# Inverting the 16x16 diagonal blocks of the delta rule's triangular systems on GpSimd instead of TensorE

## The chip, the cores and the metric

One core of one Trainium2 chip runs one launch. The time is the device time of that launch in microseconds, median of several runs. In texts and rows PE is TensorE, DVE is VectorE, ACT is ScalarE, POOL is GpSimd and SP is SyncE, which only issues DMAs here.

## What is computed

Two layers over 256 tokens of width 1024. In each layer the tokens are normalised, projected, mixed by three kinds of heads (6 gated delta rule, 6 dilated windows, 4 stick-breaking), projected back and added. A dense FFN (layer 0) or a mixture of 8 experts, 2 per token (layer 1), and a gated embedding follow. The change touches the delta-rule heads:

```python
q = l2_normalize(to_heads(q)); k = l2_normalize(to_heads(k)); v = to_heads(v)
...
tri = jnp.where(strict, beta[..., :, None] * kk * decay, 0.0) + jnp.eye(c, dtype=F32)
rhs = jnp.concatenate([v * beta[..., None], k * (beta * jnp.exp(G))[..., None]], axis=-1)
sol = lax.linalg.triangular_solve(tri, rhs, left_side=True, lower=True, unit_diagonal=True)
...
o = from_heads(rms_norm(o, norm_w))
```

with `kk` = k k^T and `qk` = q k^T * decay, and a state carried from chunk to chunk.

## The kernel before, in words

Each engine runs one instruction stream written out by hand, with waits on semaphores. `mixer_tiles` lists every PSUM tile in the order in which PE fills it and gives it one of 8 banks; `filled` and `drained` wait for these counts. Weights come as 1 MB slots into a ring of 6 (`load` on SP, L675, which waits until the slot's previous weights are used); ACT casts each slot to its upper part (`split_upper`, L636 to L638), DVE subtracts for the lower part (`split_lower`, L640 to L643), and `Split.behind` (L628) says behind which tile each engine does how many. A product of split operands is three matmuls (L1792 to L1794, or L1799, L1800 and L1803 with the weights moving).

`projections` (PE, L1835) fills: J0 (gates), ten tiles of channels I0 to I9 (q, k, v of the delta heads in tiles 0 to 4; the attention heads' q and k in 4 to 9, tile 9 is half), G and R (cumulated gates) after I4, the norm sums N2 after I7 (L1878), the token-major v (tiles V, L1897), J1 and J2 (values of the two attention kinds). ACT copies each channel tile out (L933); POOL scales it by the tokens' norm (L755, `scaled_channels`); DVE convolves tiles 0 to 4 (L1246, L1248); ACT applies silu. DVE squares q and k (L1260), PE sums the squares over each head, ACT takes the root, and `qk_normalised` on DVE takes the reciprocal (L1264) and multiplies q and k (L1267), 512 columns at a time.

`delta` then works on 12 systems of 128x128 (6 heads, 2 blocks of 128 tokens; a chunk here is 128), in four groups of three (384 columns). PE fills KK and QK (L1910) and the window products D (L1919, L1920). DVE makes `mt` = KK * beta * decay (L1282), the decayed QK (L1290), the window scores (L1295). The inverse is grown by doubling, level by level: blocks of 2^lev are joined. Per level and group POOL masks `mt` (L781), PE multiplies it with the present inverse (P, L1930), ACT copies (L1003), PE multiplies again (X, L1939), DVE subtracts (L1355); PE also transposes the inverse (Y, L1928), which ACT copies (L1006). Level 0 is only a mask, a transpose (C0) and two DVE instructions (L1306, L1309). Levels 1 to 6 follow. `ASIDE` (L112) places other work between the groups: the window softmax (max, exp on ACT L982, weigh on DVE L1324, transposes E L1949, products F L1955), stick-breaking (Z, log1p L993 to L995, softplus L1343), and the head norms (squares, scales, gate). `head_rstd` on POOL (L736) gives the norm factors.

After level 6, W0 (first L1999) uses the inverse; state, outputs and the output projection (WO) follow. The tile `xh`/`xl` (the split tokens, moved by J2) shares its memory with `attn`, which holds the window scores.

The stages around it (dense FFN, experts, embedding) are the same before and after.

Of the kernel before, what the change touches and what calls it, by code (L numbers as in the profile page):

```python
# [45 lines left out]
NLEV = 7  # L46
CQ = 9
# [53 lines left out]
def turn_tiles(t, occ, banks):  # L101

    for c, bank in banks:
# [8 lines left out]
ASIDE = (("max", 0, 2), ("exp", 2, HW), ("weigh", 3, HW), ("E", 4, HW), ("F", 6, HW), ("Z", 12, HS), ("log1p", 16, 1),  # L112
         ("squares", 13, 1), ("scales", 17, 1), ("gate", 19, 1), ("softplus", 20, HS))
# [3 lines left out]
def aside(lev, g):  # L117

    n = GS * (lev - 1) + g
    return [(kind, n - first) for kind, first, count in ASIDE if 0 <= n - first < count]  # L120


def mixer_tiles(t, L):
# [11 lines left out]
    for c in range(5):  # L135
        add(("I", L, c), "a")
# [3 lines left out]
    for c in (5, 6, 7):  # L140
        add(("I", L, c), "a")
    for c in range(3):
        add(("N2", L, c), "a")
    add(("I", L, 8), "a")
    for c in range(2):
        add(("V", L, c), "a")
    add(("I", L, 9), "a")
    for g in (1, 2):
        for b in range(NB):
            add(("J", L, b, g), "a")  # L150
    add(("V", L, 2), "v")
    for kind in ("KK", "QK"):
        for g in range(GS):
            add((kind, L, g), "v")
    for k in range(HW):
        add(("D", L, k), "v")
    for g in range(GS):
        add(("C0", L, g), "v")
    for lev in range(1, NLEV):
        for g in range(GS):  # L160
            add(("P", L, lev, g), "a")
            if lev > 1:
                add(("Y", L, lev - 1, g), "a")
# [69 lines left out]
def plan_tiles():  # L233
    t = Tiles()
    mixer_tiles(t, 0)
    for f in range(NF):
        t.add(("H", f), f % 4, "v" if f else "")
        if f == 0:
            t.add(("RB", DEPTH), 4, "v")
            t.drain(("H", f), "v")  # L240
# [5 lines left out]
    t.add(("LG",), 4, "a")  # L246
    t.add(("LT",), 6, "v")
# [104 lines left out]
for _name, _w in (("ident", P), ("ones", P), ("upto", P), ("from", P), ("headsum", P), ("slots", P),  # L352
                  ("levels", NLEV * P), ("dist", 384), ("mult", 384), ("earlier", 384), ("lower8", NE * NE),
# [6 lines left out]
def shape_constants():  # L360
# [14 lines left out]
    for s in range(NLEV):  # L375
# [31 lines left out]
def build(nc, x, stream, experts, columns, rows, final_w, consts, out):  # L407
# [9 lines left out]
    with ExitStack() as ctx:  # L417
# [20 lines left out]
        with nc.sbuf_tensor("attn", [P, 2 * KC * T], F32) as attn:  # L438
# [13 lines left out]
        y_rows = nc.dram_tensor("y_rows", (1 + NI * P, D), F32, kind="Internal").ap()  # L452
        slots_dram = nc.dram_tensor("slots_dram", (P * NI, 1), I32, kind="Internal").ap()
# [4 lines left out]
                     e1=24, gx=12, eg=12, ss=64, rs=72, rstd=2, nm=12, rden=12)  # L458
# [18 lines left out]
        rrow = area("xi", 0, T)  # L477
# [10 lines left out]
        pbuf = area("xc", 0, 1536)  # L488
        vt = area("xc", 1536, NB * DG).rearrange("p (b c) -> p b c", b=NB)
# [7 lines left out]
        o = hn  # L497
        prob = attn[:, 0:HW * 384].rearrange("p (h s) -> p h s", h=HW)
# [78 lines left out]
        s_sq, s_qk = sem("qk_squares_ready"), sem("qk_normalised")  # L577
# [10 lines left out]
        s_nil, s_zero = sem("zeros_ready"), sem("tables_zeroed")  # L588
        s_xrow, s_rows, s_slot = sem("normalised_rows_written"), sem("row_numbers_ready"), sem("slots_written")
# [74 lines left out]

        block = ctx.enter_context(nc.Block())
# [3 lines left out]
        def _(sp):  # L669
# [52 lines left out]
        def _(pool):  # L722
# [13 lines left out]
            def head_rstd(L, n):  # L736
# [4 lines left out]
                nc.gpsimd.tensor_scalar(area("ss", 32 + start, width), area("ss", start, width), 1.0 / HD, EPS, ALU.mult,  # L741
                                        ALU.add).then_inc(st.sem, st.up())
                pool.wait_ge(st.sem, st.n)
                nc.gpsimd.tensor_tensor(area("rs", start, width), area("ss", 32 + start, width), area("rs", 32, width),
                                        ALU.pow).then_inc(s_ors, 1)

            def mixers(L):
# [10 lines left out]
                scaled_channels(0, 5)  # L758
                if L == 0:
                    pool.wait_ge(s_cst, 16)  # L760
                for g in range(GS):
# [5 lines left out]
                scaled_channels(5, 10)  # L767
                for lev in range(NLEV):
                    if lev == NLEV - 1:
# [1606 lines left out]
```

## Time and profile before

| what | us |
|---|---|
| median of 3 runs (1685.26 to 1687.28) | 1686.11 |
| the profiled execution's own time | 1685.44 |
| its span in the trace | 1683.4 |
| PE busy, DVE, ACT, POOL | 1628.5, 1310.0, 1052.4, 193.7 |
| delta stage of layer 0, end of J2 and V to W0 | 101.2 to 166.9 |
| the same of layer 1 | 520.8 to 593.1 |

The span runs from the first to the last instruction of one profiled execution; busy times are of it. PE matmuls are pipelined, so a busy PE is not one at its peak. The granted clock is 1.00 at 2.4 GHz and 0.50 at 1.2 GHz. Positions in us are from the start of the span.

### The profile page before, as it was taken

The numbers are of one execution on the slowest core, as the hardware profiler recorded it, in microseconds if no ns is written. First come the engines' busy times: TensorE is split into PE (matmuls) and PEld (weight loads), VectorE is DVE, ScalarE is ACT, GpSimd is POOL, SyncE is SP. The second block draws the span as 40 slices with busy tenths as digits, with TensorE's granted clock in tenths as the row PEclk, the third lists the DMA queues.
The fourth block names the chain that finished last, engine by engine and source line by source line (L and its number), as shares of the span: only waits on it lengthen the run. The fifth ranks groups of instructions, "written<-read, shape, count | busy, mean of one in ns | idle before, by whom it ended". The sixth has DMA issues, their size and how long they took to land.

```text
span 1683.4 us, 23578 instructions
## 1 busy us (share of the span) xinstructions
PE 1628.5 (97%) x8824; PEld 1388.3 (82%) x8824; DVE 1310.0 (78%) x1222; ACT 1052.4 (63%) x1041; POOL 193.7 (12%) x176
## 2 busy tenths in 40 slices
PE   7999999999998987999999999999999999999997
PEld 7989799998998976788888888888888888888875
DVE  5986556566797657788888888888889888888985
ACT  6656343335763725677677777767667667766764
POOL 1544110000253511200000000000000000002000
PEclk9999999999997988999999999999999999999999
DMA  8430255455543003999999999999999999999991
GB/s 317 157 144 1 76 213 195 180 189 212 194 160 122 2 31 136 352 366 361 394 364 364 382 367 365 382 367 370 376 355 383 377 354 390 364 360 386 405 351 63
DMA packets 65713, 459.91 MB, mean 273 GB/s; under 512 B 7408, under 2 KB 7792, under 8 KB 11632
## 3 DMA queue, kind: packets, MB, share of 16 engines
q1 hardware_dynamic: 61904, 445.88, 69.8%
q0 software_dynamic: 3744, 13.13, 2.1%
q8 instruction: 45, 0.74, 0.2%
q14 instruction: 20, 0.16, 0.0%
HBM read 450.58 MB, written 8.40 MB: 273 GB/s over the span
## 4 chain that ended last, share of the span: by engine, by line
PE 85%; DVE 5%; ACT 2%; POOL 1%; issue 1%; DMA 0%; DVEq 0%; POOLq 0%; ACTq 0%
PE ps L1799 20%; PE ps L1803 20%; PE ps L1800 20%; PE ps L1792 4%; PE ps L1794 4%; PE ps L1793 4%; PE ps L1930 2%; PE ps L1939 2%; PE ps L2211 1%; DVE wlo L642 1%; PE ps L1999 1%; PE ps L1928 1%; PE ps L1910 1%; DVE work L1248 1%; DVE work L1264 1%
## 5 line engine op out<-in xcount | busy, mean ns | idle before, releaser
L642 DVE TENSOR_TENSOR wlo<-raw,whi 128x2048 fp32r<-128x2048 f32 x421 | 950.2, 2297 | 106.3 <-ACT whi L638 105.6
L638 ACT CAST whi<-raw 128x2048 fp32r<-128x2048 f32 x421 | 785.6, 1916 | 72.8 <-DMA raw<-in_experts 72.2
L1799 PE MATMUL ps<-whi,xh 128*128 128x512 f32 (+2 forms) x1536 | 608.8, 397 | 8.3 <-ACT whi L638 4.3
L1800 PE MATMUL ps<-whi,xl 128*128 128x512 f32 (+2 forms) x1536 | 596.1, 389 | 0.0
L1803 PE MATMUL ps<-wlo,xh 128*128 128x512 f32 (+2 forms) x1536 | 415.0, 391 | 4.2 <-DVE wlo L642 4.2
L1799 PEld LDWEIGHTS ps<-whi,xh 128*128 128x128 f32 x1536 | 289.3, 188 | 76.3 <-ACT whi L638 5.2
L1803 PEld LDWEIGHTS ps<-wlo,xh 128*128 128x128 f32 x1536 | 287.2, 189 | 70.8 <-DVE wlo L642 5.4
L1800 PEld LDWEIGHTS ps<-whi,xl 128*128 128x128 f32 x1536 | 289.6, 189 | 58.7
L1792 PE MATMUL ps<-xh,whi 128*128 128x256 f32 x656 | 186.7, 285 | 0.9 <-DVE xl L1180 0.9
L1793 PE MATMUL ps<-xl,whi 128*128 128x256 f32 x656 | 185.2, 282 | 0.0
L1794 PE MATMUL ps<-xh,wlo 128*128 128x256 f32 x656 | 185.1, 282 | 0.0
L1106 ACT ACTIVATE work<-ps 128x512 f32<-128x512 f32 x56 | 33.4, 597 | 180.4 <-PE ps L1803 180.4
L1792 PEld LDWEIGHTS ps<-xh,whi 128*128 128x128 f32 x656 | 123.8, 189 | 2.4 <-DVE xl L1180 1.0
L1793 PEld LDWEIGHTS ps<-xl,whi 128*128 128x128 f32 x656 | 123.8, 189 | 1.4 <-issue 0.5
L1794 PEld LDWEIGHTS ps<-xh,wlo 128*128 128x128 f32 x656 | 123.8, 189 | 0.0
L1188 DVE TENSOR_TENSOR xl<-ps,xh 128x512 fp32r<-128x512 f32 x64 | 44.0, 689 | 65.6 <-ACT xh L1110 55.8
L822 POOL DMA_DIRECT2D y_rows<-work x7 | 4.0, 570 | 760.4 <-ACT work L1140 760.4
L1071 ACT ACTIVATE work<-work 128x256 f32<-128x256 f32 x22 | 9.2, 418 | 110.8 <-DVE work L1514 110.8
L781 POOL TENSOR_TENSOR work<-work,cst 128x384 f32<-128x384 f32 x56 | 65.9, 1206 | 70.3 <-DVE attn L1295 27.4
L755 POOL TENSOR_TENSOR work<-work 128x256 f32<-128x256 f32 x38 | 51.6, 1379 | 52.0 <-ACT work L933 51.8
L728 POOL TENSOR_TENSOR work<-work 128x2 f32<-128x2 f32 x7 | 1.4, 205 | 416.4 <-ACT hn L875 416.4
L1003 ACT COPY work<-ps 128x384 f32<-128x384 f32 x48 | 23.1, 482 | 41.4 <-PE ps L1930 38.6
(284 smaller groups left out, 1434.4 us busy)
## 6 DMA issues: line engine op xcount, KB each, us to landing
raw<-in_experts SPq DMA_DIRECT2D x336, 1024.0 KB, 4.9
raw<-in_stream SPq DMA_DIRECT2D x85, 1024.0 KB, 4.9
y_rows<-work POOLq DMA_DIRECT2D x7, 512.0 KB, 7.6
y_rows<-work POOLq DMA_DIRECT2D x1, 2560.0 KB, 11.3
cst<-in_consts SPq DMA_DIRECT2D x1, 1383.5 KB, 13.4
h<-in_x SPq DMA_DIRECT2D x1, 1024.0 KB, 5.2
x_rows<-hn POOLq DMA_DIRECT2D x1, 1024.0 KB, 4.4
out<-work SPq DMA_DIRECT2D x2, 512.0 KB, 2.7
```

Of the source, the lines that this page charges most:

```text
L638: nc.scalar.copy(whi[:, n % RING, :], raw[:, n % RING, :]).then_inc(s_hi, 1)
L642: nc.vector.tensor_tensor(wlo[:, n % RING, :], raw[:, n % RING, :], whi[:, n % RING, :].bitcast(F32), ALU.subtract).then_inc(s_lo, 1)
L755: ins = nc.gpsimd.tensor_tensor(channel(c), channel(c), rrow, ALU.mult)
L781: nc.gpsimd.tensor_tensor(cm[:, GW * g:GW * g + GW].rearrange("p (s i) -> p s i", s=3), mt[:, GW * g:GW * g + GW].rearrange("p (s i) -> p ...
L1188: nc.vector.tensor_tensor(lo, bank(key), hi.bitcast(F32), ALU.subtract).then_inc(s_free["v"], 1)
L1792: pe.matmul(out, ah, bh, start=start, stop=False)
L1793: pe.matmul(out, ah, bl, start=False, stop=False)
L1794: return pe.matmul(out, al, bh, start=False, stop=stop)
L1799: pe.matmul(out, xu, wu, start=start, stop=False)
L1800: return pe.matmul(out, xd, wu, start=False, stop=False)
L1803: return pe.matmul(out, x[0], w[1], start=False, stop=stop)
L1930: ins = pe.matmul(bank(key, P * s, P), lhs[:, at], rhs[:, at], start=True, stop=True)
```

## The change

The inverse of each 16x16 diagonal block (12 systems x 8 blocks = 96, one per partition) is made on POOL by back substitution, and PE does levels 4 to 6 only (blocks 16, 32, 64). `mt` goes to DRAM, the diagonal blocks come back as one block per partition, both the inverse and its transpose go out into DRAM matrices that were zeroed at the start, and come back whole as `xt` and `xi`. All of these DMAs but the two zeroings are issued by SP. q and k are no longer normalised: the key norm's inverse square goes into beta, its root into the values, the query norm into the head norm's epsilon (`enq`). The order of the projections and of `ASIDE` changes.

```diff
-ASIDE = (("max", 0, 2), ("exp", 2, HW), ("weigh", 3, HW), ("E", 4, HW), ("F", 6, HW), ("Z", 12, HS), ("log1p", 16, 1),
-         ("squares", 13, 1), ("scales", 17, 1), ("gate", 19, 1), ("softplus", 20, HS))
+ASIDE = (("max", (0, 1)), ("exp", (1, 1, 1, 2, 2, 2)), ("weigh", (1, 2, 2, 3, 3, 3)), ("E", (2, 3, 3, 4, 4, 4)),
+         ("F", (3, 4, 4, 5, 5, 5)), ("Z", (5, 5, 6, 6)), ("log1p", (7,)), ("softplus", (8, 9, 10, 11)), ("squares", (6,)),
+         ("gate", (7,)), ("scales", (8,)))
...
+        def rows_of_systems(ap):
+            return ap.rearrange("(s p) i -> p s i", p=P + 1)[0:P]
+        def diagonal_blocks(ap):
+            r = (P + 1) * P // NBLK
+            flat = ap.rearrange("a i -> (a i)").rearrange("(q r) -> q r", r=r)
+            return flat[:, 0:SIDE * P].rearrange("q (j c) -> q j c", c=P)[:, :, 0:SIDE]
...
+            def blocks_out_and_in(L):
+                drained(sp, ("KK", L, GS - 1), "v")
+                sp.dma_start(rows_of_systems(m_rows), mt.rearrange("p (s i) -> p s i", i=P)).then_inc(s_mout, 16)
+                sp.wait_ge(s_mout, 16 * L + 16)
+                sp.dma_start(square(coupling), diagonal_blocks(m_rows)).then_inc(s_coupled, 16)
+            def inverses_out_and_in(L):
+                for i in range(2):
+                    sp.wait_ge(s_clear[i], 16)
+                sp.wait_ge(s_sinv, 2 * L + 1)
+                sp.dma_start(diagonal_blocks(xt_rows), square(small_t)).then_inc(s_sout[0], 16)
+                sp.wait_ge(s_sinv, 2 * L + 2)
+                sp.dma_start(diagonal_blocks(x_inv_rows), square(small)).then_inc(s_sout[1], 16)
+                for i, (to, source) in enumerate(((xt, xt_rows), (xi, x_inv_rows))):
+                    sp.wait_ge(s_sout[i], 16 * L + 16)
+                    sp.dma_start(to.rearrange("p (s i) -> p s i", i=P), rows_of_systems(source)).then_inc(s_xin[i], 16)
...
+                if key[0] == "J" and key[2:] == (1, 1):
+                    blocks_out_and_in(key[1])
+                if key[0] == "J" and key[2:] == (2, 1):
+                    inverses_out_and_in(key[1])
...
+            def small_inverses(L):
...
+                pool.wait_ge(s_coupled, 16 * L + 16)
+                m, x, u = square(coupling), square(small_t), square(outer)
+                for a in range(SIDE - 1, 0, -1):
+                    shape = [NPAIR, a, SIDE - a]
+                    nc.gpsimd.tensor_tensor(u[:, 0:a, 0:SIDE - a], m[:, 0:a, a:a + 1].broadcast_to(shape),
+                                            x[:, a:a + 1, a:SIDE].broadcast_to(shape), ALU.mult).then_inc(st.sem, st.up())
+                    pool.wait_ge(st.sem, st.n)
+                    ins = nc.gpsimd.tensor_tensor(x[:, 0:a, a:SIDE], x[:, 0:a, a:SIDE], u[:, 0:a, 0:SIDE - a],
+                                                  ALU.subtract)
...
+                nc.gpsimd.tensor_copy(square(small), small_t[0:NPAIR].rearrange("p (j i) -> p i j", i=SIDE)).then_inc(s_sinv, 1)
...
-                scaled_channels(5, 10)
+                scaled_channels(3, 7)
+                small_inverses(L)
+                scaled_channels(7, 10)
+                pool.wait_ge(s_nk, L + 1)
...
+                filled(pool, ("D", L, HW - 1))
+                for g in range(GS):
+                    mask(SMALL, g)
+                for lev in range(SMALL, NLEV):
                     for g in range(GS):
+                        if lev < NLEV - 1:
+                            filled(pool, ("P", L, lev, g))
+                            mask(lev + 1, g)
+                        for kind, k in aside(lev, g):
+                            if kind == "weigh":
+                                pool.wait_ge(s_dex, HW * L + k + 1)
+                                nc.gpsimd.tensor_tensor(prob[:, k, :], prob[:, k, :], cc("mult"), ALU.mult).then_inc(s_dpr, 1)
...
             def mixers(L):
-                for t in range(5):
+                for t in range(3):
                     convolved(L, t)
                     split.behind(("I", L, t))
                 decays(L)
                 squares_of_qk(L)
+                split.behind(("I", L, 3))
+                split.behind(("I", L, 4))
+                key_factors(L)
                 split.behind(("I", L, 5))
+                keys_with_keys(L)
+                convolved(L, 3)
+                split.behind(("I", L, 6))
+                convolved(L, 4)
+                queries_with_keys(L)
                 split.behind(("I", L, 7))
-                qk_normalised(L, 0)
-                qk_normalised(L, 1)
                 split.behind(("I", L, 8))
-                qk_normalised(L, 2)
+                decayed_keys(L)
                 split.behind(("I", L, 9))
                 delta(L)
...
-                for t in range(5):
+                for t in range(3):
                     channels(t)
...
+                channels(3)
+                channels(4)
                 channels(5)
+                opened(("N2", L))
+                pe.wait_ge(s_sq, L + 1)
+                for b in range(NB):
+                    for c in range(HG):
+                        ins = pe.matmul(bank(("N2", L), 2 * HG * b + 2 * c, 2), squares[:, T * c + P * b:T * c + P * b + P],
+                                        cc("headsum")[:, 0:P:HD], start=True, stop=True)
+                ins.then_inc(s_fill, 1)
                 channels(6)
+                inner_products(L, "KK", 3)
                 channels(7)
+                inner_products(L, "QK", 0)
+                channels(8)
                 for c in range(3):
...
+                    turned_qkv(L, c)
                 channels(9)
                 token_major(1, DW)
+                window_products(L)
                 token_major(2, DS)
...
+            def window_products(L):
+                pe.wait_ge(s_scaled, 10 * L + 10)
...
+                for lev in range(SMALL, NLEV):
                     for g in range(GS):
...
+                        if lev == SMALL:
+                            pe.wait_ge(s_xin[1], 16 * L + 16)
```

On DVE, `delta` begins with a wait for J2 and then makes the window scores, as `attn` lies over `xh` and `xl`.

## Rows read from the trace of the kernel before

**Rows 1.** The page's part 1: busy time, share, instructions.

```profile
PE 1628.5 (97%) x8824; PEld 1388.3 (82%) x8824; DVE 1310.0 (78%) x1222; ACT 1052.4 (63%) x1041; POOL 193.7 (12%) x176
```

**Rows 2.** The page's part 2: 40 slices of 42 us, in tenths.

```profile
POOL 1544110000253511200000000000000000002000
...
PEclk9999999999997988999999999999999999999999
```

**Rows 3.** Windows, layer 0: length, each engine's busy time, granted clock, DMA share, GB/s.

```profile
24.00:101.20 77.20, 76.07 (x602) 74.26 (x600) 66.19 (x80) 48.56 (x61) 29.76 (x23) 1.00 0.57 207
101.20:107.80 6.60, 6.55 (x73) 6.15 (x72) 6.21 (x19) 3.82 (x3) 0.00 (x0) 1.00 0.46 161
107.80:120.60 12.80, 10.44 (x62) 9.00 (x63) 9.69 (x17) 3.20 (x5) 12.70 (x12) 0.73 0.00 1
120.60:130.50 9.90, 9.58 (x86) 9.27 (x86) 6.94 (x19) 9.08 (x24) 4.11 (x5) 1.00 0.01 2
130.50:140.40 9.90, 9.90 (x92) 9.90 (x92) 6.22 (x15) 4.40 (x10) 5.99 (x4) 1.00 0.00 0
140.40:150.90 10.50, 10.50 (x77) 9.52 (x77) 6.31 (x10) 6.09 (x15) 7.46 (x6) 1.00 0.01 2
150.90:157.70 6.80, 6.80 (x62) 6.80 (x63) 3.36 (x6) 6.37 (x12) 5.21 (x5) 1.00 0.01 2
157.70:166.90 9.20, 6.62 (x60) 6.48 (x60) 8.98 (x16) 6.38 (x11) 0.00 (x0) 1.00 0.00 0
```

**Rows 4.** Windows, layer 1: KK, QK and D; level 6.

```profile
520.80:533.50 12.70, 12.69 (x75) 11.82 (x73) 8.76 (x22) 4.02 (x3) 0.00 (x0) 0.51 0.23 84
...
583.80:593.10 9.30, 6.73 (x61) 6.59 (x60) 9.04 (x17) 6.49 (x11) 0.00 (x0) 1.00 0.00 0
```

**Rows 5.** Timeline of PE, last projection: start, duration, [idle before <-releaser].

```profile
98.76 0.74 PE L1803 MATMUL ps<-wlo,xh 128*128 128x256 f32 x4 [1.13 <-DVE wlo L642]
...
518.09 0.73 PE L1803 MATMUL ps<-wlo,xh 128*128 128x256 f32 x4 [2.68 <-DVE wlo L642]
```

**Rows 6.** Timeline of PE: R and N2.

```profile
53.61 2.92 PE L1869 MATMUL ps<-cst,work 128*128 128x128 f32 x24
...
73.46 2.74 PE L1878 MATMUL ps<-work,cst 128*128 128x512 f32 x6
```

**Rows 7.** Timeline of ACT: copies of two tiles of channels, a cast.

```profile
35.94 0.65 ACT L933 COPY work<-ps 128x256 f32<-128x256 f32 x2 [3.31 <-PE ps L1794]
...
36.47 1.92 ACT L638 CAST whi<-raw 128x2048 fp32r<-128x2048 f32 x1
...
41.70 0.65 ACT L933 COPY work<-ps 128x256 f32<-128x256 f32 x2 [3.30 <-PE ps L1794]
```

**Rows 8.** DMA issues: KB each, median us from issue to landing.

```profile
x_rows<-hn POOLq DMA_DIRECT2D x1, 1024.0 KB, 4.4
...
slots_dram<-token,to_slot POOLq DMA_INDIRECT x4, 8.4
...
slots_dram<-slot_token POOLq DMA_DIRECT2D x1, 6.0 KB, 4.0
```

**Rows 9.** Timeline of GpSimd: small dependent instructions.

```profile
19.26 0.19 POOL L731 TENSOR_SCALAR work<-work 128x2 f32<-128x2 f32 x1
...
19.54 0.70 POOL L734 TENSOR_TENSOR work<-work 128x2 f32<-128x2 f32 x1
```

**Rows 10.** GpSimd's line 755: ns min/median/max, first and last start.

```profile
L755 POOL TENSOR_TENSOR work<-work x38: 688/810/2793, 30.9 to 505.3; 128x256 f32<-128x256 f32 x38
```

**Rows 11.** Timeline of DVE and of GpSimd, a split beside a product.

```profile
71.73 3.04 DVE L642 TENSOR_TENSOR wlo<-raw,whi 128x2048 fp32r<-128x2048 f32 x1 [0.95 <-ACT whi L638]
...
72.58 2.78 POOL L755 TENSOR_TENSOR work<-work 128x256 f32<-128x256 f32 x1
```

**Rows 12.** Groups of instructions of GpSimd: busy us, mean ns, idle before.

```profile
L781 POOL TENSOR_TENSOR work<-work,cst 128x384 f32<-128x384 f32 x56 | 65.9, 1206 | 70.3 <-DVE attn L1295 27.4 <-PE ps L1930 21.9 <-PE ps L1920 21.0
...
L755 POOL TENSOR_TENSOR work<-work 128x256 f32<-128x256 f32 x38 | 51.6, 1379 | 52.0 <-ACT work L933 51.8
```

More of the change, by code:

```diff
@@ L46 @@
 NLEV = 7
+SMALL = 4
+SIDE = 1 << SMALL
+NBLK = P // SIDE
+NSYS = NB * HG
+NPAIR = NSYS * NBLK
 CQ = 9
@@ L134, in mixer_tiles @@
     add(("RB", L), "a")
-    for c in range(5):
+    for c in range(3):
         add(("I", L, c), "a")
@@ L139, in mixer_tiles @@
         add(("R", L, g), "v")
-    for c in (5, 6, 7):
+    for c in (3, 4, 5):
         add(("I", L, c), "a")
-    for c in range(3):
-        add(("N2", L, c), "a")
+    add(("N2", L), "v")
+    n[0] += 4
+    add(("I", L, 6), "a")
+    for g in range(GS):
+        add(("KK", L, g), "v")
+    add(("I", L, 7), "a")
+    for g in range(GS):
+        add(("QK", L, g), "v")
     add(("I", L, 8), "a")
@@ L146, in mixer_tiles @@
         add(("V", L, c), "a")
+    add(("V", L, 2), "v")
     add(("I", L, 9), "a")
[L148 to L154, printed above, removed]
+    for b in range(NB):
+        add(("J", L, b, 1), "a")
     for k in range(HW):
         add(("D", L, k), "v")
-    for g in range(GS):
-        add(("C0", L, g), "v")
-    for lev in range(1, NLEV):
+    for b in range(NB):
+        add(("J", L, b, 2), "a")
+    for lev in range(SMALL, NLEV):
         for g in range(GS):
             add(("P", L, lev, g), "a")
-            if lev > 1:
+            if lev > SMALL:
                 add(("Y", L, lev - 1, g), "a")
@@ L374, in shape_constants @@
     lev = []
-    for s in range(NLEV):
+    for s in range(SMALL, NLEV):
         w = 1 << s
@@ L488, in build @@
         pbuf = area("xc", 0, 1536)
+        coupling, small_t, small, outer = (area("xc", 256 * i, 256) for i in range(4))
         vt = area("xc", 1536, NB * DG).rearrange("p (b c) -> p b c", b=NB)
@@ L497, in build @@
         o = hn
+        query_squares, key_squares = (area("n2").rearrange("p (b h) -> p b h", b=NB)[:, :, HG * i:HG * i + HG] for i in range(2))
         prob = attn[:, 0:HW * 384].rearrange("p (h s) -> p h s", h=HW)
@@ new lines, in mixers @@
+                filled(pool, ("D", L, HW - 1))
+                for g in range(GS):
+                    mask(SMALL, g)
+                for lev in range(SMALL, NLEV):
+                    for g in range(GS):
+                        if lev < NLEV - 1:
[5 more added lines that the diff above has]
+                                nc.gpsimd.tensor_tensor(prob[:, k, :], prob[:, k, :], cc("mult"), ALU.mult).then_inc(s_dpr, 1)
+                            elif kind == "scales":
+                                head_rstd(L, 0)
@@ L995, in beside @@
                         nc.scalar.activation(es, es, ACT.Ln, bias=1.0).then_inc(s_zl, 1)
-                for lev in range(1, NLEV):
+                for lev in range(SMALL, NLEV):
                     for g in range(GS):
@@ L1346, in beside @@
                         nc.vector.tensor_tensor(es[:, k, :], es[:, k, :], cc("earlier"), ALU.mult).then_inc(s_sps, 1)
-                for lev in range(1, NLEV):
+                for lev in range(SMALL, NLEV):
                     for g in range(GS):
@@ L1357, in delta @@
                             beside(kind, k)
-                    if lev in (2, 3, 4, 5):
-                        split.behind(("J", L, 1, 2), most=1)
+                        if g % 2:
+                            split.behind(("J", L, 1, 2), most=1)
                 def kept(k):
@@ L1852, in channels @@
                     ins.then_inc(s_fill, 1)
-                for t in range(5):
+                for t in range(3):
                     channels(t)
@@ L1904, in delta @@
             def delta(L):
[L1905 to L1920 removed]
                 def group(kind, lev, g, lhs, rhs):
[L1923 removed]
+                    key = (kind, L, lev, g)
                     opened(key)
```

214 lines of the change are left out of this document (112 added, 102 removed).

## The prediction

> **What bounds the kernel now.** I read the page's busy shares first: PE is busy 97% of the span [rows 1]. The slices say where another engine matters: GpSimd works in slices 2 to 4 and 11 to 14, and PE's deepest clock dip is in slice 13 [rows 2]. These are the two calls of `mixers`. The windows cut them up [rows 3, 4]. In layer 0 the projections run to 101.2, with PE busy 76.07 of 77.20 us; then come KK, QK and D (6.6 us), the transposes of level 0 with level 1 (12.8 us, the clock at 0.73, GpSimd busy 12.70 of it), level 2 (9.9), level 3 (9.9), level 4 (10.5), level 5 (6.8) and level 6 (9.2), until the first use of the inverse, W0, at 166.9. Level 5 has nothing beside it, so 6.8 us is the bare price of a level; what levels 2, 3 and 4 have above it is the window and stick-breaking work beside them. In layer 1 the same stretches stand 418 us later, but KK, QK and D take 12.7 us, since the clock was at 0.51 after a wait of 2.68 us for the last lower weight part [rows 4, 5]. All else (the dense and expert layers) is untouched, so the change is worth what W0 moves in each layer.
>
> **What goes.** Per layer: C0 and level 1, 12.8; levels 2 and 3 bare, 2 x 6.8 = 13.6; level 4's transposes, about 1.3 of the 6.8. That is 27.7 us of PE path. The work beside levels 2 and 3, 2 x 3.1 us, stays and moves to levels 4 and 5. DVE loses three reciprocals and their products. PE was busy beside them; what they cost was the late split before the last projection, 1.13 us in layer 0 and 2.68 in layer 1 [rows 5]. N2 stays at its price: 24 short passes, at R's 2.9 us for 24, in place of 2.74 us of wide matmuls [rows 6]: nothing. The token factors are small instructions under PE's projections: nothing, and 2 us at most if DVE has no slack. The six weighings go from DVE to GpSimd.
>
> **What comes: the chain that must be done before PE gets there.** Times are those of layer 0.
> - A tile of channels is 5.76 us of PE [rows 7]. Third tile filled at 41.6; G and R about 3.5, 2.9 of it R [rows 6]; three tiles 17.3; N2 2.7; one tile 5.8; KK, two thirds of the 6.6 shared by 24+24 matmuls and D, so 2.0: KK is filled at 73, and DVE has the matrix `mt` at 74.5.
> - PE's own road: tile 5.8, QK 2, tile 5.8, V 1.2, half tile 2.9, J1 8.6, so D could start at 99.3; with D 2.5 and J2 5.8 the delta stage at 107.6.
> - Rows out to DRAM: 786 KB, nearest x_rows with 4.4 us for 1 MB; issue and wait 0.4 each way: 79.5. Blocks back, 1536 pieces of 64 B: no row has it. From below 3 us, above the 8.4 us of the indirect scatters; I take 4.0, the slots' 6 KB, a plain strided DMA [rows 8]: landed at 84.
> - GpSimd: 30 dependent instructions on 1 to 64 elements, 1360 in all. A small one takes 0.19 us and 0.09 to the next [rows 9]; 256 elements take at least 0.688 us [rows 10], so 2.0 ns an element. 30 x 0.28 + 2.7 = 11.1 us. No row has three-dimensional, broadcast operands of this kind. From below 6 us (an instruction of 0.1), from above 27 us, 30 times the 0.81 + 0.09 of a 128x256. I take 11.1, as sizes are nearest to the small rows.
> - DVE in the way: a GpSimd product that began beside a DVE split took 2.78 us where 0.688 is possible, and the split 3.04 [rows 10, 11]. DVE has three such splits to do just then (2.3 us each), because they were moved behind KK and QK: 6.9 us more. Inverse at 102, its transpose at 103.
> - Then, on GpSimd behind it, the five last channels, at the median of 0.81 each: 107.1. D waits for them (the semaphore of all ten scaled tiles). So D starts at 107.1, not 99.3: 7.8 us of PE idle, and J2 stands behind D in PE's order. After such idles the clock fell in this trace, to a mean of 0.73 and of 0.51 [rows 3, 4], so D at half clock costs 2.5 more and J2 some 2: delta stage from about 120.
> - Inverse rows out (4.0), whole matrices back (786 KB each, 4.4 as x_rows): 103 + 0.8 + 4.0 + 4.4 = 112.2, before PE wants them. Not on the path.
> - SP is blocked meanwhile. Its four loads of output weights, on the way at 90 to 105 before, are issued at about 107.5 behind 1.6 MB of matrices: 5.8 MB at about 2.5 us per MB (an estimate; 1 MB alone lands in 4.4) end near 122. ACT must cast them in its order, two ahead of J2's drain and two ahead of the copies of level 4 (1.9 us each [rows 7]): copies from about 124.5.
> - From there to W0: levels 5 and 6 and the update of 4 bare, 16.3; work beside levels 2, 3 and 4, 3.1 + 3.1 + 3.7; the last level's own extra, 2.4; `scales` now in the last level, 2.0; and masks of level 5 that stand behind weighings of 1.2 us on GpSimd [rows 12], 4: together 35. W0 at 159.5 to 160, for 166.9: 7 us.
>
> Layer 1: no-wait end of J2 was 518.1 against 100.1, so all is 418 later: W0 at 578 against 593.1, 15 us. It gains more since its 2.7 us wait and its 6.1 us of half clock at KK, QK and D go (these now stand among busy tiles). Together 22 us: 1685.4 of the profiled execution, whose span is 1683.4, becomes 1663.4. The median of the three runs is 0.7 above the profiled one: 1664.
>
> **The rivals.**
> 1. *The cover holds.* The small blocks cross DRAM in 3 us, GpSimd is not blocked, PE idles under 2 us and keeps its clock. W0 at about 152 and 570: 15 + 23 = 38 us, 1648. For it: PE has 26 us between KK and D. Against: the serial sum above is 33.
> 2. *GpSimd becomes the bound; slower.* If each small instruction costs 0.9 us, as a 128x256 does, the inverse takes 27 + 6.9 us, 16 more than forecast, and each us of it delays D, J2 and W0 directly: 2 x 16 = 32, 1696. It is slower than now from 11 us a layer more, that is from 0.74 us per instruction (forecast 0.37). For it: 38 products of 128x256 have a mean of 1.38 us and a maximum of 2.79 in company of DVE [rows 10, 12]; against: DVE has the three reciprocals less to do and waits for PE more often.
>  The Trainium skill, SBUF — State Buffer, section "SBUF: two separate sides", states an exclusive lock on a port pair held for the whole instruction whenever GpSimd meets a two-input DVE instruction; by that rule, the trace agrees (2.78 us), and rival 2 grows with each DVE instruction that is in the stretch.
> 3. *The 64 B pieces are slow.* Each such DMA takes the scatters' 8.4 us [rows 8]: 4.4 us more on the first leg, delaying D, and 4.4 on the second, of which the weights behind it feel most: up to 8 a layer, 1680.
>  The Trainium skill, DMA: Bandwidth & Descriptors, section "Specifications", asks for at least 512 B a piece, with a read-modify-write below; no row here has 64 B pieces.
> 4. *The blocks are no saving*, as levels were hidden anyway: excluded as a whole, since PE is full in levels 2 to 5 [rows 3], but a variant is left: the weighing chain (max, exp, weigh, transposes) needs the time that four levels gave it, and PE waits for it 10 us a layer more. 1684, no change.
>
> **How the numbers follow.** Forecast 0.48, its own range 1654 to 1674; rival 1, 0.18; rival 2, 0.20, most of it slower; rival 3, 0.08; rival 4, 0.06, half of it within the bound. 0.2% (3.4 us) is about what a measurement of this kernel tells from no change. Faster 0.76, same 0.05, slower 0.19. The range reaches from rival 1 with a little less (1644) to rival 2 (1696); beyond are a perfect cover and a GpSimd near its upper bound, under 2 in 10.
>
> **What would show it.** In the changed profile: GpSimd's subtract and product lines at 0.2 to 0.5 us each and a block of 16 to 20 us; a PE wait before D (window products) of about 8 us, released by GpSimd's channel line; the clock at half in D; the blocks' DMA landing in 4 us; ACT's casts just before the first copy of level 4; W0 at 160 and 578. A GpSimd block over 29 us, or a wait before D over 19, proves rival 2. No wait before D proves rival 1. If W0 comes more than 40 us after level 4's first copy, rival 4 is at work. Wrong altogether would be a different time outside the two stages, for nothing else is touched.

## The result, and the profile after

| | before | after |
|---|---|---|
| median of 11 runs of each, us | 1685.97 (1680.21 to 1687.49) | 1679.13 (1670.97 to 1682.34) |
| the profiled execution, span | 1685.44, 1683.4 | 1672.73, 1670.7 |

The ratio is 0.9954 [0.9939, 0.9969]: 7.8 us faster (1686.0 x 0.0046), where 22 were forecast. The executions of after differ by 11 us, mostly with their mean clock (0.975 in that of 1670.97 us, 0.966 to 0.970 from 1678 us up), and the profiled one is the second fastest, so the runs below are compared by ratios and the profiles by positions.

The page of after, its part 1, answers [rows 1]:

```profile
PE 1592.4 (95%) x8476; PEld 1356.1 (81%) x8476; DVE 1259.0 (75%) x1168; ACT 1031.9 (62%) x991; POOL 206.8 (12%) x229
```

PE has 36.1 us of work less, DVE 51.0, yet the span is only 12.7 shorter: most of PE's saving became idle time. The windows of layer 0 (columns as in [rows 3]) say where:

```profile
24.00:100.40 76.40, 76.40 (x613) 75.58 (x611) 59.17 (x95) 42.90 (x53) 43.82 (x55) 0.98 0.48 169
100.40:103.40 3.00, 0.01 (x1) 0.00 (x0) 0.00 (x0) 0.58 (x1) 3.00 (x6) 1.00 0.65 64
103.40:113.90 10.50, 9.84 (x72) 8.91 (x72) 0.59 (x2) 0.07 (x1) 5.46 (x6) 0.84 1.05 338
113.90:123.60 9.70, 2.92 (x24) 2.75 (x24) 2.29 (x5) 8.57 (x8) 1.97 (x2) 0.91 1.01 421
123.60:139.20 15.60, 12.07 (x55) 11.41 (x56) 9.23 (x14) 8.91 (x21) 11.20 (x8) 0.51 0.04 16
139.20:156.50 17.30, 15.38 (x137) 14.71 (x135) 10.73 (x20) 12.15 (x23) 7.22 (x7) 1.00 0.00 1
156.50:163.90 7.40, 3.24 (x24) 3.03 (x24) 6.33 (x14) 3.52 (x7) 0.00 (x0) 0.70 0.00 0
```

Up to 100.4 PE is full. Then it idles 3.0 us before D, 0.7 behind J2, 6.8 of 9.7 us around level 4's first products, 3.5 and 1.9 us in the levels, 4.2 of the last 7.4: 20.0 us in 63.5, where before it had 5.3 in 65.7 [rows 3]. What each wait ends with is in PE's timeline (start, duration, engine, line, tile, count, [idle before <-releaser]): D, first P, first update of level 4, two transposes E, level 6, W0.

```profile
103.43 0.50 PE L2009 MATMUL ps<-work 64*128 64x128 f32 x4 [3.02 <-POOL work L837]
...
114.01 0.79 PE L2035 MATMUL ps<-work 128*128 128x128 f32 x5 [0.74 <-DVE attn L1401]
...
123.65 0.66 PE L2044 MATMUL ps<-work 128*128 128x64 f32 x2 [6.72 <-issue]
...
129.14 0.87 PE L2054 MATMUL ps<-cst,attn 128*128 128x128 f32 x3 [1.41 <-POOL attn L881]
...
133.17 1.41 PE L2054 MATMUL ps<-cst,attn 128*128 128x128 f32 x4 [1.98 <-POOL attn L881]
...
156.55 0.63 PE L2044 MATMUL ps<-work 128*128 128x64 f32 x4 [1.97 <-ACT work L1101]
...
163.95 1.30 PE L2106 MATMUL ps<-work 128*128 128x64 f32 x5 [4.16 <-DVE work L1447]
```

The longest wait names no releaser. ACT's timeline does: three of the four casts of output weights waited for a DMA, and level 4's copies stand behind them.

```profile
113.83 1.90 ACT L657 CAST whi<-raw 128x2048 fp32r<-128x2048 f32 x1 [12.79 <-DMA raw<-in_stream]
116.30 1.90 ACT L657 CAST whi<-raw 128x2048 fp32r<-128x2048 f32 x1 [0.57 <-DMA raw<-in_stream]
...
121.28 1.90 ACT L657 CAST whi<-raw 128x2048 fp32r<-128x2048 f32 x1 [0.55 <-DMA raw<-in_stream]
123.08 1.61 ACT L1098 COPY work<-ps 128x384 f32<-128x384 f32 x4
```

Why the weights were late stands in SP's timeline (the queue that issues them): they come behind the four transfers of the inverses, which SP could not issue before GpSimd was done.

```profile
99.36 0.33 SPq L737 DMA_DIRECT2D xt_rows<-work  x1
99.98 0.40 SPq L739 DMA_DIRECT2D x_inv_rows<-work  x1
102.23 0.38 SPq L742 DMA_DIRECT2D work<-xt_rows  x1
103.42 0.38 SPq L742 DMA_DIRECT2D work<-x_inv_rows  x1
103.84 6.91 SPq L714 DMA_DIRECT2D raw<-in_stream  x5
```

GpSimd's timeline shows the inversion, 30 instructions from 82.50 to 99.26:

```profile
82.50 0.44 POOL L816 TENSOR_TENSOR work<-work 96x15 f32<-96x15 f32 x1 [8.60 <-DMA work<-m_rows]
...
84.31 0.27 POOL L819 TENSOR_TENSOR work<-work 96x39 f32<-96x39 f32 x1
84.66 2.38 POOL L816 TENSOR_TENSOR work<-work 96x48 f32<-96x48 f32 x1
87.12 0.28 POOL L819 TENSOR_TENSOR work<-work 96x48 f32<-96x48 f32 x1
...
99.92 3.45 POOL L837 TENSOR_TENSOR work<-work,hn 128x256 f32<-128x256 f32 x5
```

DVE's timeline shows what ran beside it, four instructions with an operand in PSUM and then a split:

```profile
82.78 1.94 DVE L1387 SCALAR_TENSOR_TENSOR work<-ps,work 128x384 f32<-128x384 f32 x4
84.63 2.28 DVE L661 TENSOR_TENSOR wlo<-raw,whi 128x2048 fp32r<-128x2048 f32 x1
```

The page's DMA part shows its transfers (KB each, median us from issue to landing):

```profile
m_rows<-work SPq DMA_DIRECT2D x2, 768.0 KB, 4.1
...
work<-m_rows SPq DMA_DIRECT2D x2, 96.0 KB, 2.6
xt_rows<-work SPq DMA_DIRECT2D x2, 96.0 KB, 2.9
x_inv_rows<-work SPq DMA_DIRECT2D x2, 96.0 KB, 3.4
```

So the forecast chain (84 to 102, copies at 124.5, a wait before D, clock halves after it) is nearly what happened (82.5 to 99.3, copies at 123.1). The saving was lost behind it.

**Where in the kernel.** PE's timeline gives the positions of four events: W0 of layer 0, the first product of layer 1's norm, W0 of layer 1, the experts' first gather by PE. The table has the stretches between them in us, for each kernel's profiled execution, and the granted clock in the 26.9 us behind W0 of layer 0.

| kernel | to W0 | behind W0 | layer 1 to W0 | to the gather | rest | clock |
|---|---|---|---|---|---|---|
| before | 166.9 | 274.6 | 151.6 | 60.7 | 1029.6 | 0.94 |
| after | 163.9 | 278.0 | 138.8 | 58.3 | 1031.6 | 0.77 |
| a1_again | 163.5 | 278.0 | 141.4 | 62.0 | 1032.8 | 0.77 |
| a2_loads_first | 160.4 | 277.9 | 135.3 | 61.5 | 1032.5 | 0.77 |
| a3_loop_left_out | 154.5 | 278.1 | 130.9 | 62.2 | 1033.2 | 0.77 |
| a4_warm | 164.9 | 275.7 | 144.2 | 58.5 | 1031.0 | 0.87 |
| b1_d_early | 165.3 | 275.5 | 141.1 | 58.4 | 1031.2 | 0.90 |
| b2_weigh_dve | 163.6 | 278.0 | 138.5 | 61.5 | 1031.6 | 0.77 |
| b3_scales_late | 162.1 | 274.6 | 141.7 | 70.5 | 1032.1 | 0.94 |
| d1_before_no_reciprocals | 165.4 | 277.2 | 141.5 | 60.5 | 1029.5 | 0.81 |
| c2_loads_and_d | 155.7 | 275.5 | 133.6 | 61.6 | 1032.2 | 0.90 |
| b4_all | 152.5 | 277.5 | 128.4 | 60.5 | 1032.1 | 0.80 |
| c1_all_and_busy | 152.2 | 275.4 | 129.2 | 57.9 | 1032.1 | 0.87 |
| c3_all_loop_left_out | 153.6 | 277.8 | 128.8 | 60.4 | 1031.2 | 0.79 |

Two rows are of executions well above their medians: b3's (1682.96, 9.0 above) and a3's (1660.84, 9.2 above). Layer 0 won 3.0 us at W0 and lost 3.4 before layer 1. All that is left of the gain is layer 1 up to W0, 12.8 us here and 10.2 when the same kernel ran again.

The stretch to the gather goes by the clock too. Behind W0 of layer 1 it was 0.94 in c1 (57.9 us to the gather), 0.90 in after (58.3), 0.81 before (60.7), 0.76 in a1 (62.0) and 0.50 in b3 (70.5). Two of these windows, c1's and b3's, columns as in [rows 3]:

```profile
556.80:583.70 26.90, 23.61 (x160) 20.07 (x161) 17.74 (x32) 6.04 (x16) 5.28 (x4) 0.94 0.00 1
...
578.30:605.20 26.90, 26.87 (x120) 23.45 (x120) 11.36 (x21) 4.12 (x12) 0.38 (x2) 0.50 0.00 1
```

In b3 PE was busy all the time and the clock still stayed low; why is not shown.

### The profile page after: what moved, and what is told of

It reads as the page before. It is cut to its first block, busy times and chain, and to the rows that moved or that the text cites. A ratio compares the mean times of both kernels' runs of the same rounds, so it can differ in the third digit from the quotient of the medians.

```text
span 1670.7 us, 22777 instructions
## 1 busy us (share of the span) xinstructions
PE 1592.4 (95%) x8476; PEld 1356.1 (81%) x8476; DVE 1259.0 (75%) x1168; ACT 1031.9 (62%) x991; POOL 206.8 (12%) x229
## 4 chain that ended last, share of the span: by engine, by line
PE 88%; POOL 3%; DVE 3%; DMA 2%; issue 2%; ACT 2%; SPq 0%; DVEq 0%; POOLq 0%; ACTq 0%
PE ps L1898 20%; PE ps L1902 20%; PE ps L1899 20%; PE ps L1891 6%; PE ps L1893 6%; PE ps L1892 6%; PE ps L2318 1%; PE ps L2106 1%; DMA raw<-in_experts 1%; POOL work L816 1%; POOL work L819 1%; PE ps L2035 1%; PE ps L1871 1%; PE ps L2044 1%; DMA m_rows<-work 0%
## 5 line engine op out<-in xcount | busy, mean ns | idle before, releaser
L1899 PEld LDWEIGHTS ps<-whi,xl 128*128 128x128 f32 x1536 | 291.4, 190 | 58.5
L837 POOL TENSOR_TENSOR work<-work,hn 128x256 f32<-128x256 f32 x38 | 43.0, 1160 | 34.1 <-ACT work L1033 34.1
L1613 DVE TENSOR_TENSOR work<-ps,hn 128x256 f32<-128x256 f32 x22 | 9.3, 424 | 46.3 <-PE ps L1893 46.2
L1033 ACT COPY work<-ps 128x256 f32<-128x256 f32 x38 | 12.3, 374 | 49.0 <-PE ps L1893 49.0
## 6 DMA issues: line engine op xcount, KB each, us to landing
cst<-in_consts SPq DMA_DIRECT2D x1, 1127.5 KB, 12.8
```

Of the source, the lines that this page charges most:

```text
L837: ins = nc.gpsimd.tensor_tensor(channel(c), channel(c), rrow, ALU.mult)
L1899: return pe.matmul(out, xd, wu, start=False, stop=False)
```

## The experiments

Twelve kernels ran in three groups, each against the kernel before on its chip (medians 1687.39, 1686.71 and 1686.30). The theory: the inversion holds SP's queue, hence the weights, ACT's casts and PE's update. The rivals: GpSimd's arithmetic; half clock; the wait for D; the weighings; and that the gain has nothing to do with the blocks.

**The changed kernel once more.**

> The changed kernel unchanged, run and profiled again, to see what of the gain is steady. The forecast was 22 us less than before. In the one profile of after, W0 came at 163.95 us (before 166.9) and 580.8 us (before 593.1), and by the second layer's projections the first layer's 3 us were gone again. Theory A (the clock: each idle of PE in the delta stage is followed by a stretch at 1.2 GHz, and where those fall differs from run to run): 7 to 8 us less than before in the median, and this profile differs from the other one by the length of its half-clock stretches, about half a microsecond of time per microsecond at the low level. Theory B (a fixed queue of waits costs what is missing): the profile repeats the other one to 1 us.

1680.24 (1679.71 to 1681.41), 0.9961 [0.9948, 0.9975]. This is the base for the others of its group. Theory A fits: layer 0 repeats to 0.4 us, and where the two profiles part the clock does too (behind W0 of layer 1, 0.76 for 0.90).

**The weights' loads ahead of the wait for the inverses.**

```diff
-                if key[0] == "J" and key[2:] == (2, 1):
+                if key[0] == "WO" and key[2:] == (1, 0):
                     inverses_out_and_in(key[1])
```

> SyncE issues three of the four output-weight loads ahead of the exchange of the inverses, not behind it. Theory B (SyncE blocked, so the weights land late, ScalarE casts them late, and its copies of level 4 and with them PE's first update wait): ScalarE's casts end before 116 us, PE's idle before the first update of level 4 falls from 6.7 and 4.5 us to under 2, W0 comes 4 to 6 us earlier in each layer, 8 to 12 us less in all. Rival (GpSimd's chain or the window-softmax chain is the bound): W0 stays within 2 us.

1666.65 (1665.09 to 1669.52), 0.9876 [0.9861, 0.9891]: 13.6 us below a1. In PE's timeline the update's wait is nearly gone:

```profile
120.88 0.29 PE L2044 MATMUL ps<-work 128*128 128x64 f32 x1 [0.92 <-issue]
```

One moved call is worth nearly twice what the whole change brought. The queue is the largest single loss.

**The substitution left out.** The loop runs over `range(1, 0, -1)`: 14 of 15 steps are left out.

> 14 of the 15 steps of the substitution on GpSimd are left out, so the small inverses are nearly identities; all else stays. GpSimd's block falls from 17 to about 1.5 us. If GpSimd's time passes to the end one to one (rival 2 of the prediction): W0 15 us earlier in each layer, 30 us less. Theory: only the 3.0 and 2.6 us wait before D and, by way of the weights that are then loaded early, the 6.7 and 4.5 us idle before level 4's update go, with half clock behind them: W0 9 to 11 us earlier, about 20 us less. If neither matters: under 5 us less.

1651.69 (1647.85 to 1660.84), 0.9784 [0.9771, 0.9798]: 28.5 us below a1, for 2 x 16.0 us of GpSimd (83.34 to 99.33 above). By the medians its time passes almost one to one; the profiled execution, the longest of its six, is only 18.9 shorter than a1's (spans of 1658.8 and 1677.7), near the 20 of the theory. And this also frees SP's queue (the transfers of the inverses were issued at 83.91), so it doesn't tell arithmetic from queue; a2 and c3 do.

**PE kept busy in its gaps** by matmuls whose result is overwritten: 11 before D, 26 and 6 before the first updates of levels 4 and 6, 14 before W0.

> PE does matmuls of two constants into a bank that it is about to overwrite, where it idles: 11 before D, 26 before the first update of level 4, 6 before that of level 6, 14 before W0; nothing else changes. Theory A (clock): the mean granted clock rises from 0.97 to 0.98 or more, the half-clock stretches in and behind the delta stage go, and the time falls 8 to 14 us against the changed kernel. Theory B alone (waits, not clock): time unchanged within 2 us, or longer where the added matmuls outlast the wait.

1675.08 (1672.80 to 1676.48), 0.9926 [0.9912, 0.9939]: 5.2 us below a1, mean clock 0.98 for 0.97. The table says that nothing of it was won ahead of W0 (164.9 against 163.5, and 144.2 against 141.4), all behind it: 2.3 and 3.5 us. Level 6, with fillers in it, even took 14.5 us for a1's 13.6.

**D alone.** The eighth tile of scaled channels goes ahead of the inversion, D waits for eight (Z, later, for all ten).

```diff
-                scaled_channels(3, 7)
+                scaled_channels(3, 8)
                 small_inverses(L)
-                scaled_channels(7, 10)
+                scaled_channels(8, 10)
...
-                pe.wait_ge(s_scaled, 10 * L + 10)
+                pe.wait_ge(s_scaled, 10 * L + 8)
```

> The changed kernel, but GpSimd scales the eighth tile of channels ahead of the small inverses, and D waits for eight tiles, not ten (it reads no more); the stick-breaking products wait for ten. D's wait of 3.0 and 2.6 us goes. If that wait is on the path to the end: W0 3 us earlier in each layer, 6 to 8 us less than the changed kernel's 1680. Theory (the late weights and ScalarE's casts end later than D and J2 anyway): D and J2 end 3 us earlier, PE's idle before the first update of level 4 grows by as much, W0 stays within 1 us, time within 2 us of 1680.

1679.87 (1673.65 to 1682.38), 0.9956 [0.9941, 0.9971]: no gain. Level 4's first product began at 111.85 for 114.01 in after, its first update at 125.40 for 123.65. The 3.0 us before D was slack, since the weights were late anyway.

**The same with the weights' loads ahead.**

> Two edits on the changed kernel: the output weights' loads ahead of the wait for the inverses (alone 0.9876), and the window products D behind the eighth scaled channel tile, which stands ahead of the inversion (alone 0.9956, no gain). Theory (PE's wait of 3.0 and 2.6 us before D was only hidden because the late weights made PE wait afterwards anyway; with the weights early it counts): 5 us below the loads alone, 1661, ratio 0.985. Rival (D's wait is worth nothing, as level 4 then waits for the inverses just the same): 1666, ratio 0.988.

1659.64 (1658.67 to 1663.76), 0.9846 [0.9833, 0.9859], against 0.9876 for a2: 5 us. The same edit that was worth nothing alone is worth what PE waited there, 3.0 and 2.6, as soon as the later wait is gone.

**The weighings back on DVE.**

```diff
-                            if kind == "weigh":
-                                pool.wait_ge(s_dex, HW * L + k + 1)
-                                nc.gpsimd.tensor_tensor(prob[:, k, :], prob[:, k, :], cc("mult"), ALU.mult).then_inc(s_dpr, 1)
...
+                    elif kind == "weigh":
+                        dve.wait_ge(s_dex, HW * L + k + 1)
+                        nc.vector.tensor_tensor(prob[:, k, :], prob[:, k, :], cc("mult"), ALU.mult).then_inc(s_dpr, 1)
```

> The changed kernel, but the six weighings of the window softmax go back to VectorE. Theory (the softmax chain on GpSimd, interleaved with the masks of level 5, holds PE at the transposes E, 1.4 and 2.0 us, and with them level 5): W0 2 to 4 us earlier in each layer, 4 to 8 us less. Rival (VectorE becomes late with its splits and the softmax maxima, as it has 3.4 us more to do): within 2 us of 1680, or slower.

1676.17 (1669.49 to 1687.59), 0.9947 [0.9923, 0.9971]. Against b1 of the same group the intervals overlap: inconclusive, 1.5 us by the ratios. The traces show a small gain: from the first update of level 4 to the first product of level 5 it took 11.2 us in both layers, a1 12.3, both at a clock of 0.50.

**The head scales behind the last level** instead of ahead of its last subtraction.

```diff
-                    elif kind == "scales":
-                        head_scales(L, 0)
...
                 kept(0)
                 kept(1)
+                head_scales(L, 0)
```

> The head scales, which DVE and GpSimd make in the last level ahead of its last subtraction, moved behind the last level, in the changed kernel. Theory (they lie on the path to W0, about 2 us per layer with the wait of 4.2 and 3.8 us before W0): 4 us less than the changed kernel, 1675 to 1676, ratio 0.9937. Rival (the output stage needs them at once and the time comes back there): 1679, ratio 0.996.

1673.98 (1671.12 to 1683.89), 0.9944 [0.9926, 0.9962]. The theory's figure by the ratio, but the interval overlaps a1's. Seven of its 12 times lie from 1671.1 to 1674.1, at a mean clock of 0.970 to 0.975, and five from 1682.3 to 1683.9, at 0.962 to 0.966, so a gain in the whole time is likely, not shown. What it gives ahead of W0 is plain in the traces: level 6 takes 11.7 for 13.6 (a1) in layer 0, 12.1 for 14.0 in layer 1.

**All four repairs.**

> Together: three output-weight loads ahead of the exchange, D waits for eight tiles, weighings on VectorE, and the first head part's scaling moved from the last level to behind W0. Theory: the parts add up, since with early weights D's wait counts: 13 from the loads (measured), 6 from D, 5 from the weighings, 4 from the scaling: 28 us less than the changed kernel, about 1652. Rival (one of the others fills the gap at once, or the clock falls as often as before): 1660 or more.

1654.33 (1651.05 to 1657.43), 0.9805 [0.9777, 0.9832]: 33 us faster than before, 26 than the change. The single effects by the ratios (about 14, 5, 1.5 and 3, the last two not clear of noise) come to 23.5 of these 26. What PE still waits for in layer 0 (rows of its timeline):

```profile
111.47 1.25 PE L2034 MATMUL ps<-work 128*128 128x128 f32 x6 [2.44 <-DMA work<-x_inv_rows]
...
121.44 0.52 PE L2053 MATMUL ps<-cst,attn 128*128 128x128 f32 x3 [2.97 <-DVE attn L1414]
```

**The same with the substitution left out** (14 of 15 steps, as in a3).

> The version with all four repairs, with 14 of the 15 substitution steps left out (so the blocks' inverses are not those of the reference). Theory (with the loads and D ahead, PE waits for the inverses only 2.4 and 2.0 us in the two layers, so GpSimd's 15 us per layer are nearly covered): 1654 less 4 to 6, 1649, ratio 0.977. Rival (GpSimd's time passes one to one, as it did in the changed kernel, where leaving it out gave 28 us): 1630, ratio 0.966.

1652.73 (1651.59 to 1653.80), 0.9799 [0.9787, 0.9812]: nothing measurable, and clearly not 28 us. Theory's side, but even the 4 to 6 us did not come. SP's timeline of this kernel says why:

```profile
80.98 16.48 SPq L714 DMA_DIRECT2D raw<-in_stream  x5
97.58 0.35 SPq L737 DMA_DIRECT2D xt_rows<-work  x1
97.98 1.46 SPq L739 DMA_DIRECT2D x_inv_rows<-work  x1
103.48 0.38 SPq L742 DMA_DIRECT2D work<-xt_rows  x1
104.49 0.93 SPq L742 DMA_DIRECT2D work<-x_inv_rows  x1
```

The inverses were ready at 85.4 and left at 97.6: now they wait behind the loads, which wait for free slots of the ring. Right behind a load they also took 5.9 and 6.5 us to land, for 2.9 and 3.4 in b4, so the last matrix was fetched at 104.49, in b4 at 104.22. The conflict on SP's queue has turned round, and GpSimd's 16 us a layer are covered by it.

**The version with all repairs, PE busy in its gaps** (14 extra matmuls before level 4's first product, 18, 5 and 3 before E, 12 before level 6's update, 10 before W0).

> The version with all four repairs (1654.3, ratio 0.9805) with PE given idle-time matmuls whose result is overwritten, ahead of its five waits of over 1 us per layer that are left (level 4's first product, the transposes E of the first three window heads, the last level's update, W0). Theory (the idle gaps cost twice, by themselves and by the half clock behind them, about 5 us in all as in the earlier run of this kind): 1649, ratio 0.977. Rival (with the gaps already short, the clock no longer depends on them, and the fillers only lengthen them a little): 1654 to 1657, ratio 0.981 or above.

1650.02 (1648.69 to 1656.42), 0.9797 [0.9782, 0.9812]. The medians differ by 4.3 us, the ratios only by 0.0008, and the intervals overlap: not shown by the times. The profiles tell more. Windows of c1, the update of level 4 with level 5, level 6, and behind W0, then the same of b4_all:

```profile
115.10:138.30 23.20, 23.17 (x207) 22.76 (x207) 17.50 (x35) 14.93 (x36) 6.45 (x5) 1.00 0.04 15
138.30:152.20 13.90, 12.04 (x107) 11.64 (x105) 9.50 (x17) 9.54 (x15) 2.72 (x2) 1.00 0.00 1
...
152.20:179.10 26.90, 23.61 (x155) 20.01 (x156) 17.49 (x32) 6.04 (x16) 5.28 (x4) 0.87 0.00 1
```

```profile
116.30:140.80 24.50, 20.02 (x154) 19.32 (x155) 17.43 (x35) 14.89 (x36) 6.01 (x6) 0.86 0.05 20
140.80:152.50 11.70, 7.95 (x63) 7.53 (x62) 9.59 (x17) 9.62 (x15) 2.72 (x2) 0.87 0.00 0
...
152.50:179.40 26.90, 24.11 (x148) 20.22 (x148) 15.39 (x28) 5.83 (x16) 5.28 (x4) 0.80 0.01 2
```

At full clock level 4's update and level 5 are 1.3 us shorter. Behind W0 the clock rose too, and there the table shows 275.4 for 277.5. Level 6 became 2.2 longer, by the fillers themselves. They need a bank that ACT's copy has to free, so in PE's timeline of c1 they begin at 144.00, behind the wait that they were to fill, and hold the update up until 146.78; ACT had copied its first operands by 144.3:

```profile
144.00 2.94 PE L2004 MATMUL ps<-cst 128*128 128x128 f32 x24 [1.54 <-ACT work L1095]
146.78 2.79 PE L2051 MATMUL ps<-work 128*128 128x64 f32 x24
```

So c1 does not tell what a full clock alone is worth. For level 6 two kernels without fillers do: 11.7 us at 0.87 (b4_all) and at 1.00 (b3). There another engine's answer is late, and PE's own speed is hidden by it.

**The kernel before without the reciprocals.** Normalisation is left out: the reciprocal is taken of one column, and q and k are scaled by a constant. DVE took 3.34 us for each of the six reciprocals of 128x512, and 0.69 for the product behind each; the scaling by a constant takes 0.78.

```diff
-                nc.vector.reciprocal(pbuf[:, 512 * c:512 * c + 512],
-                                     pbuf[:, 512 * c:512 * c + 512]).then_inc(st.sem, st.up())
+                nc.vector.reciprocal(pbuf[:, 512 * c:512 * c + 1],
+                                     pbuf[:, 512 * c:512 * c + 1]).then_inc(st.sem, st.up())
```

> The kernel before, with VectorE's reciprocals of the key and query norms cut from 512 columns to 1 and the product replaced by a constant factor: the normalisation is left out, the rest stays. It tells how much of the change's gain the token factors bring alone. Theory: PE's waits for the last lower weight part (1.13 and 2.68 us) and the half clock behind the second go, 5 to 10 us less than before, which is all of the change's 7. Rival (the reciprocals were hidden): under 2 us.

1676.08 (1670.68 to 1679.72), 0.9933 [0.9909, 0.9957]: 10.6 us faster than before, with no block inverted anywhere. Its layer 1 up to W0 is 10.1 us shorter (141.5), that of a1 10.2 (141.4). Its windows for KK, QK and D of layer 1 show what [rows 4, 5] cost:

```profile
518.30:526.10 7.80, 6.61 (x73) 6.17 (x72) 7.35 (x21) 3.88 (x3) 1.04 (x2) 1.00 0.52 193
```

6.6 us of products at full clock with 1.2 of waiting, instead of 12.7 at 0.51 behind a wait of 2.68. That is 8.8 of the 10.1 (2.7 and 6.1).

## Why the prediction was right or wrong

The direction was right and the time is inside the range, but the gain is a third of the forecast. Two steps failed: the sum from level 4's copies to W0, and the assumption that what W0 gains is kept behind it. Step by step:

- *What bounds the kernel*: right. PE's work fell by 36 us, and the span only where nothing else became late.
- *The chain up to the inverse*: right in size. The block began 1.5 us early (out 4.1, back 2.8), took 16.8 instead of 18, with three instructions held up about 2 us each by DVE's splits (2.38, 2.23 and 2.31 against 0.3), as forecast. The wait before D was 3.0 instead of 7.8: the block ended 2.7 early, its transpose and the five channels took 4.1 instead of 5.1, and PE came to D 1.1 late.
 The Trainium skill, SBUF — State Buffer, section "SBUF: two separate sides", is narrower than the rule in rival 2: a two-input DVE instruction takes the lock only if both inputs are in SBUF. The trace agrees: the splits did it, but the products for the decayed QK, which read PSUM and SBUF and ran on DVE from 82.78 to 84.72, did not: the block's five instructions between 83.02 and 84.58 took 0.23 to 0.27 us.
- *SP blocked, weights at 122, copies from 124.5*: right (123.1), and a2 shows it as a cause, 13.6 us. The largest loss was in the sum. Level 4's first product came at 114.0, not at about 120, which changed nothing, as its copies waited for the weights.
- *"From there to W0 ... together 35"*: **this step failed**. It was 40.3 (123.65 to 163.95), 26.7 for level 4's update and level 5 (23.4 in the sum: 2.7 + 6.8 + 9.9 and the 4 of the weighings) and 13.6 for level 6 (11.2: 6.8 + 2.4 + 2.0). `scales` was sized right: without it level 6 takes 11.7, 1.9 less (b3). What is left is 4.9 above the bare level, not 2.4. PE waits 1.97 us there for ACT, whose order has `log1p` (two activations and a table load) ahead of the copies, and against the level's products it now comes later: it ran from 151.42 to 155.70 with the level's first product at 150.37, before from 155.47 to 159.77 with that at 157.48. No run moved it back. ACT's timeline after, and then before:

```profile
151.42 1.48 ACT L1090 ACTIVATE attn<-attn 128x1536 f32<-128x1536 f32 x1
...
154.22 1.48 ACT L1092 ACTIVATE attn<-attn 128x1536 f32<-128x1536 f32 x1
155.60 0.46 ACT L1098 COPY work<-ps 128x384 f32<-128x384 f32 x1
```

```profile
155.47 1.50 ACT L993 ACTIVATE attn<-attn 128x1536 f32<-128x1536 f32 x1
...
158.28 1.49 ACT L995 ACTIVATE attn<-attn 128x1536 f32<-128x1536 f32 x1
```

 In level 5 and the update of 4 the sum put the clock at nothing; it was 0.50 up to level 5 and 0.90 in it. The weighings gave 1.1 a layer (b2), not 4. With them on DVE this part takes 24.5 (b4_all), and 23.2 at full clock (c1), for 19.4 in the sum without them. So the work beside the levels was mis-sized as well, by some 4 us. Which part of it stays open: PE waits for the transposes E 3.4 us in after and 4.5 in b4_all (2.97 and 1.50), so the chain of the window softmax is late on either engine. Two layers at 5 us are 10 of the 14 that are missing.
- *"The change is worth what W0 moves in each layer"*: **this step failed too**. W0 of layer 0 moved 3.0, and layer 1 began 0.5 later than before. Behind W0 the clock was 0.77 for 0.94. In the table the stretch behind W0 follows that clock: 274.6 at 0.94, 275.4 to 275.7 at 0.87 to 0.90, 277.2 to 278.1 at 0.77 to 0.81. PE came there from a level with 4.2 of 7.4 us idle. a4 shows it by an edit: with fillers ahead of W0 the clock was 0.87 and the stretch 2.3 us shorter than a1's. Costing the half clock only in D and J2 was the error: it is free where another engine is late, and costs where PE is full.
- *Layer 1 gains more, 15*: the mechanism was right, as d1 shows, but it is the whole gain. A forecast of 7 us a layer for the blocks stands against 3.0 in layer 0, then given back, and 0.1 (a1) to 2.7 (the profile after) in layer 1 beyond d1.
- *The rivals*: 1 did not hold, yet b4_all, with the cover repaired, is at 1654, near its 1648. 2: an instruction cost 0.36 us with its gap, the three stalls of 2.0 taken off ((16.8 - 6.0) / 30; forecast 0.37, breakeven 0.74); the price of each us of the chain was near what it said by a3's medians, 28.5 for 32, and 18.9 by its profile. 3: 96 KB in 64 B pieces landed in 2.6 to 3.4 us here; with weight loads under way the medians were 6.9 and 7.2 (a3), 5.9 and 6.5 (c3), still under 8.4.
 The Trainium skill, DMA: Bandwidth & Descriptors, section "Specifications", asks for 512 B a piece. In the trace as many pieces of 512 B (`m_rows`, 768 KB) landed in 4.1 us: a piece of 64 B took no longer than one of 512 B, a byte five to six times as long, and against the 4.0 taken for it no penalty showed. 4: its sign was met, as W0 came 40.9 us after level 4's first copy (123.08), over the 40 that it names. But weighing made PE wait 3.4 us in layer 0, a third of what the rival needs; the sign cannot tell the rival from the late `log1p` and the clock.

Open: from the gather on, all changed kernels are 1.4 to 3.6 us longer than before (1031.0 to 1033.2 against 1029.6, d1 1029.5), in code that is the same. No experiment tried it. The profiled execution of a1, which is near the medians, is 7.0 us longer than that of after: 2.6 in layer 1 up to W0, 3.7 to the gather, 1.2 behind it, and 0.4 less in layer 0.

## What to carry to other kernels

A block taken off the full engine is worth what the next late thing leaves of it: before building it, write the order of every queue that its transfers join, and ask which load stands behind a wait for the new result (here one call moved on SP gave 13.6 us, more than the change). Price an edit again after each repair: D's wait was worth 0, then 5 us, and GpSimd's inversion 28, then 0. Look at what a filler itself waits for, or it runs behind the gap and adds to it (c1). And split a change that does two things: a cheap stand-in for each part (d1) would have shown that leaving out the reciprocals alone gains as much as the whole change.

## What the runs showed of the hardware

- What half clock (1.2 GHz) costs depends on where it falls. Level 6 took 11.7 us at 0.87 (b4_all) and at 1.00 (b3). Behind W0, with the same code, 277.9 at 0.77 (a2) stand against 275.5 at 0.90 (c2): a clock lower by 0.13 over 26.9 us is 7 us more at half clock (2 x 0.13 x 26.9), and cost 2.4. From W0 of layer 1 to the gather b3 had 0.74 over 70.5 us, which is 36.7 us at half clock (2 x 0.26 x 70.5), after 0.94 over 58.3, which is 7.0: 29.7 more cost 12.2.
- A reciprocal of 128x512 on DVE took 3.34 us, a product of that size 0.69.
- A dependent GpSimd instruction with three-dimensional, broadcast operands on 96 partitions took 0.21 to 0.32 us for 15 to 64 elements and started 0.08 after the one before; four times the elements cost 0.1 us. Three that began beside a DVE split took 2.2 to 2.4.
- DMAs of 1536 pieces of 64 B took 2.6 to 3.4 us from issue to landing, no more than the 6 KB of [rows 8] (4.0). Issued behind 1 MB loads that were still under way they took 5.9 to 7.2 (medians of a3 and c3).
